# Ten pairs of gate blocks computed with seven block products instead of eight on half of the contraction

### Which function is being tuned?

```python
D_MODEL = 2048
SEQ = 256
DEPTH = 2
IN_WIDTHS = (ATTN_WIDTH, ATTN_WIDTH, ATTN_WIDTH, ATTN_WIDTH,      # 1536 each
             CONV_WIDTH, CONV_WIDTH, CONV_WIDTH, CONV_WIDTH,
             RET_WIDTH, RET_WIDTH, RET_WIDTH, RET_WIDTH,
             D_MODEL, D_MODEL, D_MODEL)                           # g_a, g_c, g_r

def hybrid_layer(x, pre_g, post_g, w_in, conv_w, conv_b, w_branch_a, w_branch_c, w_branch_r, w_out):
    h = rms_norm(x, pre_g)
    proj = h @ w_in
    (q_a, k_a, v_a, z_a, u_c, b_c, c_c, z_c,
     q_r, k_r, v_r, z_r, g_a, g_c, g_r) = jnp.split(proj, cuts, axis=-1)
    ...
    merged = (jax.nn.sigmoid(g_a) * (o_a @ w_branch_a)
              + jax.nn.sigmoid(g_c) * (o_c @ w_branch_c)
              + jax.nn.sigmoid(g_r) * (o_r @ w_branch_r))
    y = merged @ w_out
    return x + rms_norm(y, post_g)
```

### Which lines change?

Ten pairs of neighbouring gate blocks (in each layer one of attention, two of conv, two of retention) are computed differently on the first eight of their sixteen contraction tiles. There the product is seen as 2x2 blocks: two token tiles by two groups of four contraction tiles, times two groups of four contraction tiles by two column blocks. Instead of eight block products of 12 matmuls there are seven, which need sums of weight chunks (VectorE adds one raw chunk to another, four times for each pair), sums of token blocks (made once for each layer, split into sh_lead and sh_trail), and sums of results (copies of an accumulator by ScalarE, subtractions and additions into gates by VectorE, the sigmoid after them). Each product has its own weight operand, so its chunk is split for one token tile alone, in halves of 6 matmuls; the other eight contraction tiles go as before, and their halves stand between the products. The tail of conv goes gates 0 and 1, branches 0 and 1, gates 2 and 3, branches 2 and 3. There are five raw slots instead of four, given out by which one is free first, and to make room post_gain shares the memory of v_sb and q_sb (and is loaded later), prodT that of probsT. Below is the diff's core; the rest renames places, steps and semaphores to fit.

```diff
-RAW_SLOTS = 4
+RAW_SLOTS = 5
...
+PLAIN_TAIL = tuple(("gate", j) for j in range(OUT_BLOCKS)) + tuple(("branch", j) for j in range(OUT_BLOCKS))
+MIXED_TAIL = tuple((kind, j + i) for j in (0, 2) for kind in ("gate", "branch") for i in range(2))
+TAIL = {"attention": PLAIN_TAIL, "conv": MIXED_TAIL, "retention": PLAIN_TAIL}
+PAIRED_GATES = {"attention": (2,), "conv": (0, 2), "retention": (0, 2)}
...
+PRODUCTS = {"p1": ((0, 0), None), "q5": ((0, 0), (1, 0)), "p6": ((0, 0), (1, 1)), "p7": ((1, 0), (1, 1)),
+            "q3": ((1, 1), None), "p2": ((0, 1), None), "q4": ((0, 0), (0, 1))}
+PAIR_ORDER = ("p1", 0, "q5", 0, "p6", 0, "p7", 0, "q3", 1, "p2", 1, "q4", 1, 1)
+PAIR_CHUNK_ORDER = ((0, 0), (1, 0), (0, 2), (1, 1), (0, 3), (1, 2), (0, 1), (1, 3))
+SUM_AFTER = {"q5": "p1", "p6": "q5", "p7": "p6", "q4": "p2"}
...
+def layer_units():
+    units, n = [], 0
+    while n < NBLOCKS:
+        if n in PAIRS:
+            at = [2 * CHUNK, 2 * CHUNK]
+            for step in PAIR_ORDER:
+                if step in PRODUCTS:
+                    units += [(step, n, part) for part in range(CHUNK // HALF)]
+                else:
+                    units.append(("half", n + step, at[step]))
+                    at[step] += HALF
+            n += 2
+        else:
+            units += [("half", n, k) for k in range(0, BLOCKS[n][2], HALF)]
+            n += 1
+    return units
...
+FORMS = {"p6": 0, "q3": 1, "p7": 2, "q5": 3}
+FORM_STEPS = ("whole", "sums", "lead", "trail")
+FORMS_FROM = 2 * B
+PAIR_COPY_DUE = {UNIT_AT[kind, n, 1] + AHEAD: (kind, n) for n in PAIRS for kind in ("p1", "p6", "p7")}
+PAIR_REST_DUE = {UNIT_AT[kind, n, 1] + AHEAD + 1: (kind, n) for n in PAIRS for kind in ("p6", "p7")}
+SUM_DUE = {UNIT_AT[before, n, 1]: (kind, n) for n in PAIRS for kind, before in SUM_AFTER.items()}
...
-        prodT = sb("prodT", [P, HPB, 2 + SEQ])
         probs = sb("probs", [P, HPB, 3 * P])
         probsT = sb("probsT", [P, HPB, 3 * P])
+        prodT = probsT[:, :, 0:2 + SEQ]
+        sh_lead = sb("sh_lead", [P, len(FORMS), CHUNK, P], F32R)
+        sh_trail = sb("sh_trail", [P, len(FORMS), CHUNK, P], F32R)
...
+                    slot, _before, free_at = SLOT_OF[l, i]
+                    if free_at is not None:
+                        sp.wait_ge(*split_done(*free_at))
+                    elif i >= PIECES + 1:
+                        sp.wait_ge(*split_done(0, PIECES - 1))
...
-                pool.dma_start(post_gain[:, :], post_g[l:l + 1, :].to_broadcast((P, D_MODEL))).then_inc(post_gain_in, 16)
...
+                pool.dma_start(post_gain, post_g[l:l + 1, :].to_broadcast((P, D_MODEL))).then_inc(post_gain_in, 16)
...
+            def product(l, h, what, n, part):
+                slot = (l * HALVES + h) % SPLIT_SLOTS
+                p_step, q_step, again = STEP["pair", "p1", n], STEP["pair", "q5", n], False
+                if part == 0:
+                    if what == "p1":
+                        pe.wait_ge(*side_bank_free(l, p_step))
+                    elif what == "q5":
+                        pe.wait_ge(*side_bank_free(l, q_step))
+                        pe.wait_ge(form_trail, TILES * (l + 1))
+                    elif what in ("p6", "p7"):
+                        pe.wait_ge(pair_copied, 2 * pair_no(l, n) + 1 + (what == "p7"))
+                    elif what == "q3":
+                        pe.wait_ge(*bank_free(l, n + 1))
+                pe.wait_ge(*split_done(l, h))
+                if what in ("p1", "p6", "p7"):
+                    acc, again = side(l, p_step), what != "p1"
+                elif what == "q5":
+                    acc = side(l, q_step)
+                else:
+                    acc = {"q3": bank(n + 1, 0), "p2": bank(n, 0), "q4": bank(n, 1)}[what]
+                for i in range(HALF):
+                    k = HALF * part + i
+                    if what in FORMS:
+                        lead, trail = sh_lead[:, FORMS[what], k, :], sh_trail[:, FORMS[what], k, :]
+                    else:
+                        k_of, t = {"p1": (k, 0), "p2": (CHUNK + k, 0), "q4": (CHUNK + k, 1)}[what]
+                        lead, trail = hT_lead[:, k_of, tok(t)], hT_trail[:, k_of, tok(t)]
+                    wl = w_lead[:, slot, i * COLS:(i + 1) * COLS]
+                    wt = w_trail[:, slot, i * COLS:(i + 1) * COLS]
+                    opens = k == 0 and what in ("p1", "q5", "q3")
+                    closes = k == CHUNK - 1 and what != "q3"
+                    pe.matmul(acc[:, :], lead, wl, start=opens, stop=False, skip_group_check=again)
+                    pe.matmul(acc[:, :], lead, wt, start=False, stop=False, skip_group_check=again)
+                    last = pe.matmul(acc[:, :], trail, wl, start=False, stop=closes, skip_group_check=again)
+                last.then_inc(half_done, 1)
...
+                elif what in SUM_AFTER and part == 0:
+                    act.wait_ge(summed, len(SUM_AFTER) * pair_no(l, n) + list(SUM_AFTER).index(what) + 1)
...
+                elif kind == "gate" and n in PAIR_OF:
+                    act.wait_ge(*moved_out(l, n))
+                    for t in range(TILES):
+                        cols = slice(COLS * j, COLS * (j + 1))
+                        act.activation(gates[:, t, cols], gates[:, t, cols], ACT.Sigmoid,
+                                       scale=x_rstd[:, t:t + 1]).then_inc(gate_ready, 1)
...
+            def pair_copy(l, what, n):
+                mixer, j = BLOCKS[n][3][1], BLOCKS[n][3][3]
+                t, col = {"p1": (0, j), "p6": (0, j + 1), "p7": (1, j)}[what]
+                act.wait_ge(*done_product(l, what, n))
+                if what == "p1" and MIXERS.index(mixer) == 1:
+                    for i in range(2):
+                        act.wait_ge(*moved_out(l, branch_block(MIXERS[0], j + i)))
+                elif what == "p1" and mixer == MIXERS[0] and j == 0 and l > 0:
+                    act.wait_ge(residual_out, l * (16 * OUT_BLOCKS))
+                elif what == "p1" and MIXERS.index(mixer) == 2:
+                    act.wait_ge(*merged_tiles(l, TILES * (j + 2)))
+                dst = gates[:, t, COLS * col:COLS * (col + 1)]
+                step = STEP["pair", "p1", n]
+                copied = act.activation(dst, side(l, step)[:, :], ACT.Copy)
+                if what == "p7":
+                    copied.then_inc(drained[bank_no(l, step)], 1)
+                else:
+                    copied.then_inc(pair_copied, 1)
+            def form_lead_of(l):
+                act.wait_ge(form_summed, 5 * (l + 1))
+                for t in range(TILES):
+                    act.activation(sh_lead[:, 2 * t:2 * t + 2], forms[:, 2 * t:2 * t + 2], ACT.Copy).then_inc(form_lead, 1)
...
+            def chunk_sum(l, what, n):
+                into, added = [CHUNK_LIST.index((n + i, c)) for i, c in PRODUCTS[what]]
+                dst = raw[:, SLOT_OF[l, into][0], :]
+                dve.wait_ge(*split_done(l, UNIT_AT[SUM_AFTER[what], n, CHUNK // HALF - 1]))
+                dve.wait_ge(*chunk_landed(l, into))
+                dve.wait_ge(*chunk_landed(l, added))
+                dve.tensor_tensor(dst, dst, raw[:, SLOT_OF[l, added][0], :], ALU.add).then_inc(summed, 1)
+            def pair_rest_of(l, what, n):
+                j, p_step, q_step = BLOCKS[n][3][3], STEP["pair", "p1", n], STEP["pair", "q5", n]
+                t, col = {"p6": (0, j + 1), "p7": (1, j)}[what]
+                if what == "p6":
+                    dve.wait_ge(*done_product(l, "q5", n))
+                    dve.wait_ge(pair_copied, 2 * pair_no(l, n) + 2)
+                else:
+                    dve.wait_ge(*step_drained(l, p_step))
+                rest = dve.tensor_tensor(gates[:, t, COLS * (j + 1):COLS * (j + 2)], side(l, q_step)[:, :],
+                                         gates[:, t, COLS * col:COLS * (col + 1)], ALU.subtract)
+                if what == "p6":
+                    rest.then_inc(pair_rest, 1)
+                else:
+                    rest.then_inc(drained[bank_no(l, q_step)], 1)
+            def form_work(l, what):
+                f11, f12, f21, f22 = [forms[:, f] for f in range(len(FORMS))]
+                if what == "whole":
+                    for t in range(TILES):
+                        k = slice(0, 2 * CHUNK)
+                        dve.tensor_tensor(forms[:, 2 * t:2 * t + 2].rearrange("p f k s -> p (f k) s"),
+                                          hT_lead[:, k, tok(t)].bitcast(F32), hT_trail[:, k, tok(t)].bitcast(F32),
+                                          ALU.add).then_inc(form_summed, 1)
+                elif what == "sums":
+                    dve.wait_ge(form_summed, 5 * l + 2)
+                    dve.tensor_tensor(f22, f21, f22, ALU.subtract).then_inc(form_summed, 1)
+                    dve.tensor_tensor(f21, f11, f21, ALU.subtract)
+                    dve.wait_ge(form_summed, 5 * l + 3)
+                    dve.tensor_tensor(f11, f22, f11, ALU.subtract).then_inc(form_summed, 1)
```

(112 more changed lines are left out.)

169 lines of the change are left out of this document (94 added, 75 removed).

### What did one profiled run look like?

How to read it: one execution, slowest core, us unless ns; L and a number is a source line. 1 busy time by engine, 2 the same in 40 slices (tenths; PEclk the granted TensorE clock), 3 DMA queues, 4 the chain that set the end, 5 groups by cost and what they waited for, 6 DMA issues and landing times.

```text
span 2743.0 us, 30433 instructions
## 1 busy us (share of the span) xinstructions
PE 2732.6 (100%) x12264; PEld 2268.3 (83%) x12264; DVE 1924.2 (70%) x2558; ACT 1222.0 (45%) x1404; POOL 27.5 (1%) x35
## 2 busy tenths in 40 slices
PE   9999999999999999999999999999999999999998
PEld 7888888888888888888878888888888888888887
DVE  6788744777655898858567887457676558977584
ACT  6454544444443334444454545444444433434443
POOL 0000000000000000000000000000000000000000
PEclk9999999999999999999999999999999999999999
DMA  9555566565555555556575555555656565555563
GB/s 333 184 172 196 170 200 194 190 199 188 196 195 190 184 184 176 182 195 221 180 238 175 184 190 179 197 188 187 202 193 198 188 197 177 191 171 182 199 215 138
DMA packets 264732, 529.10 MB, mean 193 GB/s; under 512 B 8464, under 2 KB 8848, under 8 KB 264336
## 3 DMA queue, kind: packets, MB, share of 16 engines
q1 hardware_dynamic: 260976, 517.50, 57.4%
q10 hardware_dynamic: 2608, 4.78, 0.5%
q0 software_dynamic: 1008, 4.87, 0.5%
HBM read 522.94 MB, written 4.19 MB: 192 GB/s over the span
## 4 chain that ended last, share of the span: by engine, by line
PE 99%; DVE 0%; issue 0%; ACT 0%; DVEq 0%; POOL 0%; POOLq 0%
PE ps L651 32%; PE ps L652 32%; PE ps L653 32%; PE ps L586 0%; PE ps L606 0%; PE ps L604 0%; PE ps L603 0%; PE ps L582 0%; PE ps L567 0%; PE ps L587 0%; PE ps L581 0%; PE ps L669 0%; DVE gates L1183 0%; DVE w_trail L913 0%; DVEq L231 0%
## 5 line engine op out<-in xcount | busy, mean ns | idle before, releaser
L913 DVE TENSOR_TENSOR w_trail<-raw,w_lead 128x1024 fp32r<-128x1024 f32 x973 | 1188.7, 1225 | 763.8 <-ACT w_lead L723 754.4
L723 ACT ACTIVATE w_lead<-raw 128x1024 fp32r<-128x1024 f32 x973 | 1028.3, 1060 | 1394.1 <-PE ps L653 1387.3
L651 PE MATMUL ps<-w_lead,hT_lead 128*128 128x512 f32 x3328 | 1299.1, 390 | 0.8 <-issue 0.4
L653 PE MATMUL ps<-w_lead,hT_trail 128*128 128x512 f32 x3328 | 1295.2, 389 | 0.0
L652 PE MATMUL ps<-w_trail,hT_lead 128*128 128x512 f32 x3328 | 1295.1, 389 | 0.0
L651 PEld LDWEIGHTS ps<-w_lead,hT_lead 128*128 128x128 f32 x3328 | 625.0, 188 | 131.1 <-issue 2.2
L653 PEld LDWEIGHTS ps<-w_lead,hT_trail 128*128 128x128 f32 x3328 | 624.9, 188 | 130.0
L652 PEld LDWEIGHTS ps<-w_trail,hT_lead 128*128 128x128 f32 x3328 | 625.1, 188 | 128.4
L651 PE MATMUL ps<-w_lead,oT_lead 128*128 128x512 f32 x576 | 224.3, 389 | 0.0
L653 PE MATMUL ps<-w_lead,oT_trail 128*128 128x512 f32 x576 | 224.1, 389 | 0.0
L652 PE MATMUL ps<-w_trail,oT_lead 128*128 128x512 f32 x576 | 224.1, 389 | 0.0
(11 more groups left out here) (102 smaller groups left out, 781.7 us busy)
## 6 DMA issues: line engine op xcount, KB each, us to landing
raw<-w_in SPq DMA_DIRECT2D x381, 1024.0 KB, 5.1
raw<-w_out SPq DMA_DIRECT2D x32, 1024.0 KB, 5.0
raw<-w_branch_a SPq DMA_DIRECT2D x24, 1024.0 KB, 5.0
raw<-w_branch_c SPq DMA_DIRECT2D x24, 1024.0 KB, 5.0
raw<-w_branch_r SPq DMA_DIRECT2D x24, 1024.0 KB, 5.0
raw<-w_in SPq DMA_DIRECT2D x5, 512.0 KB, 5.0
gates<-x SPq DMA_DIRECT2D x4, 512.0 KB, 13.5
post_gain<-post_norm_g POOLq DMA_DIRECT2D x2, 1024.0 KB, 8.2
```

The source lines that it names most:

```text
L651: pe.matmul(acc, lead[:, k, tok(t)], wl, start=(k == 0), stop=False)
L653: last = pe.matmul(acc, trail[:, k, tok(t)], wl, start=False, stop=(k == BLOCKS[n][2] - 1))
L723: act.activation(w_lead[:, h % SPLIT_SLOTS, :], raw[:, i % RAW_SLOTS, part:part + HALF * COLS], ACT.Copy).then_inc(lead_ready, 1)
L913: dve.tensor_tensor(w_trail[:, s, :], raw[:, i % RAW_SLOTS, part:part + HALF * COLS], w_lead[:, s, :].bitcast(F32), ALU.subtract).then_inc ...
```

### What were the times without the change?

| | |
|---|---|
| median of 3 runs | 2745.49 us (2745.38 to 2746.4) |
| profiled execution, span | 2743.0 us |
| TensorE busy | 2732.6 us (100% of the span), 12264 matmuls |
| VectorE busy | 1924.2 us (70%) |
| ScalarE busy | 1222.0 us (45%) |
| DMA moved | 529.10 MB, mean 193 GB/s |
| chain that ended last | PE 99% |

### What did the forecast say?

The prediction took TensorE to bound the kernel before, with VectorE keeping up narrowly beside it. 2745.5 us less 27 us of matmuls plus 50 us of waits gave 2768.5 us; it predicted 2768 us, range 2729 to 2786 us.

### What happened to the run time?

The edit cost 2.4% of the run time.

The changed kernel takes 2811.3 us (median of four runs, 2809.88 to 2812.89) against 2745.5 us: a ratio of 1.0238, with a 95% interval of 1.0225 to 1.0252. It is slower by 66 us.

A forecast was written before the change was run, and what follows sets the result against it.

The forecast's parts named there:

- The saving: Ten pairs of gate blocks: twelve matmuls fewer each, 120 x 0.224 = 27 us, all on the path.
- VectorE as the limit in the tails: Per pair of gate blocks in the tails: VectorE gets 20.7 us more work, while TensorE needs only 40.3 us.
- a lead of about 7 us: VectorE's lead, bounded by four split slots: three units of 2.7 us less 1.06 us of ScalarE's copy.
- Where no side work falls: Conv's second pair: TensorE waits under 1 us.
- 50 us of waits: Tails of both layers: TensorE waits on VectorE 25 us for each layer, 50 us in all.
- well below its limit: ScalarE: gains six split copies and three bank copies per pair and still stays well below its limit.
- the count: Work against lead, unit by unit: waits of about 4 (attention), 6 and under 1 (conv), 14 us (retention) per layer.
- The other side: Tails: VectorE's lead absorbs most waits, only some 12 us are left, giving 2730 us; chance of faster 0.24.

### Why was the prediction right in its direction and too low in its price?

**What made the kernel slower.** TensorE does 120 matmuls less, worth 27.2 us, and loses 92.7 us in the tails, where it waits, mostly for weight splits, and runs at a lower clock behind some of the waits. The main cause is VectorE's 40 chunk sums of 2292 ns: with the sums cut to one column, and so left out of the products, and everything else kept, the kernel took 2763.8 instead of 2811.3 us, 47.5 us less. The second is the order of the queues of ScalarE and VectorE: with the sigmoids of the paired gates and each mixer's last out step (ScalarE's lead and VectorE's trail of oT) moved three units back (a unit is one half: 12 matmuls, or 6 in one of the seven products), all work kept, it took 2784.6 us, 26.7 us less. With both edits it took 2737.9 us, 73.4 us less, so the two add up almost exactly. The rest, 20.7 us by the spans, stays then; the pair's six more splits and its additions to the gates are what is left to cause it, which was argued and not tried by itself, and up to 2 us of it can be the start of the kernel, which differs from run to run.

**The saving.** Predicted: 120 matmuls of 0.224 us, 27 us, all on the path. It is right: branch stages give 0.2267 us for each, and with the sums cut to one column conv's second pair takes 40.80 us for its 180 matmuls, no more than they need.

**VectorE as the limit in the tails.** Predicted: 20.7 us more VectorE work for each pair, a chunk sum at 2.3 us, a lead of about 7 us, and waits where the side work of the mixers falls. The sum is 2.292 us, and the places are right: the stages between the tails lose nothing, retention loses most.

**Where no side work falls.** Predicted: under 1 us for conv's second pair. It lost 2.1 us of the 2.7 us that it saves. With pairs only at conv's and retention's second places the kernel took 2743.8 us, the same as before within the interval. A sum and three splits are 5.9 us of VectorE in a row for 5.4 us of TensorE, and an eviction of a branch block (2.6 us) comes just before. The lead is also shorter there than the prediction says. It took three units of 2.7 us, and idle work put on VectorE in the kernel before bears that out for halves of 12 matmuls: 7.3 us of it cost no wait, 8.5 us cost 1.4. But inside a pair two of three units are halves of 6 matmuls, so three units are 24 matmuls, 5.4 us, and less the copy of 1.06 us some 4.4 us, an estimate. What this shorter lead cost was not tried by itself. So the change had next to nothing to win at its best places either.

**The step that failed: 50 us of waits.** The prediction priced the waits as VectorE's work less TensorE's time and the lead, and put ScalarE aside as "well below its limit". The loss was 92.7 us. By stages of the first layer (attention's pair, conv's first, conv's second, retention's two) the count said waits of 4, 6, under 1 and 14 us; TensorE's waits over 0.4 us came to 4.3, 7.7, 1.4 and 16.2 us, and the loss to 9.7, 12.0, 2.1 and 23.1 us. So the waits were near the count. That is luck in part, as the count put one cause of waits aside: without it, as measured below, they come to 45 us. And it had no term for what is lost beside the waits. Two terms were missing.

The first is the order of the queues. ScalarE is busy for 46% of the span and holds the splits up all the same, because its next lead stands behind an instruction that waits for VectorE. In the changed kernel, between retention's two pairs (timeline; idle and releaser in brackets):

```profile
1196.46 2.29 DVE L1163 TENSOR_TENSOR raw<-raw 128x2048 f32<-128x2048 f32 x1
...
1198.67 1.28 DVE L1262 TENSOR_TENSOR gates<-ps,gates 128x512 f32<-128x512 f32 x2
1199.99 1.33 ACT L955 ACTIVATE gates<-gates,stat 128x512 f32<-128x512 f32 x2 [6.21 <-DVE gates L1262]
1201.23 1.99 ACT L928 ACTIVATE w_lead<-raw 128x1024 fp32r<-128x1024 f32 x2
1202.30 2.36 DVE L1153 TENSOR_TENSOR w_trail<-raw,w_lead 128x1024 fp32r<-128x1024 f32 x2 [2.35 <-ACT w_lead L928]
1203.67 0.77 PE L854 MATMUL ps<-w_lead,hT_lead 128*128 128x512 f32 x1 [5.47 <-DVE w_trail L1153]
```

VectorE adds, ScalarE takes the sigmoid, then writes the lead, then VectorE the trail, and then TensorE goes on: four steps one after the other, in which VectorE, the busier of the two, is idle for 2.35 us. Before the change the gates went from the accumulator through ScalarE alone. With the sigmoids of the paired gates alone moved back the kernel took 2804.2 us, 7.1 us less; the other 19.6 us came when the out steps were moved too. One of those, in conv's first pair of the changed kernel:

```profile
733.62 1.29 DVE L1397 TENSOR_TENSOR probs<-qT,kT 128x512 f32<-128x512 f32 x2
734.34 1.23 ACT L1026 ACTIVATE oT_lead<-probs 128x512 fp32r<-128x512 f32 x2 [5.14 <-DVE probs L1397]
...
735.96 3.88 ACT L928 ACTIVATE w_lead<-raw 128x1024 fp32r<-128x1024 f32 x4
...
738.32 0.50 PE L854 MATMUL ps<-w_lead,hT_lead 128*128 128x512 f32 x1 [3.41 <-DVE w_trail L1153]
```

Four leads for splits stand behind the out step. Conv's out steps waited for VectorE in the kernel before as well, up to 2.9 us, at no cost to TensorE. The move shifts work in both queues, and what each of them had in the 19.6 us was not separated. The Trainium skill, on the page "TensorE: Matmul & The Clock Gate", section "Architectural detail: the array is 16× 32×32, not 1× 128×128", says of ScalarE's and VectorE's queues that they are strictly first in, first out; by that rule a later due place is the cure, and the run with the moved places, 26.7 us faster, agrees. Counting only when VectorE was idle during TensorE's waits hides this: it was idle for 10.4 of the 63.6 us. The idle time of VectorE ahead of those waits, while TensorE still lives on its lead, is not in that count; the run with the moved places is the measure of both.

The second is the clock. Behind some of the waits the granted clock fell to 0.50, the lower of its two levels, 1.2 GHz. TensorE waited 2.84 us and then ran three matmuls in 1.28 us, 0.427 us each instead of 0.227 (changed kernel, attention's pair; in lines left out lie the two matmuls between each of these; last the window that shows the granted clock):

```profile
340.20 0.79 PE L854 MATMUL ps<-w_lead,hT_lead 128*128 128x512 f32 x1 [2.84 <-DVE w_trail L1153]
...
341.64 0.63 PE L854 MATMUL ps<-w_lead,hT_lead 128*128 128x512 f32 x1
...
342.92 0.63 PE L854 MATMUL ps<-w_lead,hT_lead 128*128 128x512 f32 x1
...
340.00:345.00 5.00, 4.80 (x11) 3.79 (x12) 2.79 (x5) 2.76 (x4) 0.00 (x0) 0.50 0.65 211
```

The Trainium skill, same page, section "Wait — 56ns, not 53.3ns?", gives 426.7 ns from start to start for 512 columns on the cold array, and the trace agrees; for the warm one it gives 215.7 ns, where this kernel shows 226.7 ns, and the measurement decides. Idle work put on VectorE in the kernel before did the same (one run): behind waits of 3.5 us and more the clock fell, behind 1.4 us it did not, and 14.9 us came on top of 38.9 us of waiting. In the changed kernel the mean clock went from 0.999 to 0.989; that is 28 us of the span, waits at the low clock included. Of the 92.7 us lost 60.5 are TensorE's waits and 32 are spent while it counts as busy. Most of the 32 is the clock: 149 matmuls start over 0.33 us after the one before with no wait between, against 21 in the kernel before, and 128 more at 0.2 us each are 26 us, an estimate.

With the order mended and the sums whole, TensorE's waits grew by 45.1 us over the kernel before (55.5 us outside busy instead of 10.4) and 22 us more went while it was busy:

```profile
span 2783.0 us, 30613 instructions
...
PE 2727.5 (98%) x12144; PEld 2251.9 (81%) x12144; DVE 2129.5 (77%) x2736; ACT 1297.3 (47%) x1498; POOL 28.8 (1%) x34
```

So the 50 us of the count come near to what VectorE's load does in waits alone. Missing were the waits that the order of the queues adds and the time that follows all of them at a low clock.

**The other side.** The case for a faster kernel was that most waits would be absorbed by the lead, 2730 us. With the sums whole and the order mended it is still 2784.6 us, so it was far off. With ten pairs the time came under that of before, 2746.2 us beside it, only when the sums were left out as well, 2737.9 us.

### What carries over to other kernels?

Fewer matmuls are worth nothing where the operand preparation of the other engines has no room: here seven products for eight save 2.7 us of TensorE for each pair and ask 7.4 us of splits and 9.2 us of sums from VectorE, and even the pairs in quiet places came out even. Where a step of one engine waits for another, put it later in the queue, behind the work that feeds the critical engine: three units later won 7.1 us for the sigmoids, which the change had turned into a handoff, and 19.6 us more for the out steps, whose wait had been harmless until the queues filled. When units get shorter, count the lead anew: the same four slots hold fewer us of work. Price a wait of TensorE by more than its length, since where the clock falls behind it the matmuls that follow take 0.427 us instead of 0.227.

### What was not expected of the hardware?

The clock did not fall behind every long wait. In the changed kernel it was 1.00 around a wait of 2.2 us (1139 to 1145 us) and 0.77 from 1180 to 1185 us around a wait of 3.29 us; with the sigmoids and out steps moved back and all work kept the same wait of 3.29 us was followed by a window at 1.00, while one of 2.85 us in attention's pair was followed by 0.50. The same places differ too: a wait of 2.25 us, harmless in the changed kernel, is followed by a window at 0.66 there, and so is the wait of 3.27 us of the second layer, the twin of the harmless one (windows of the run with both moves):

```profile
340.00:345.00 5.00, 4.37 (x10) 3.47 (x11) 4.89 (x6) 1.38 (x2) 0.00 (x0) 0.50 0.63 206
...
1135.00:1140.00 5.00, 5.00 (x21) 4.32 (x20) 5.00 (x8) 0.82 (x2) 0.00 (x0) 0.66 0.00 0
...
1175.00:1180.00 5.00, 1.96 (x9) 1.63 (x10) 4.87 (x8) 2.95 (x3) 0.00 (x0) 1.00 0.16 31
1180.00:1185.00 5.00, 4.80 (x21) 3.66 (x20) 4.88 (x7) 3.19 (x3) 0.00 (x0) 1.00 1.01 379
...
2565.00:2570.00 5.00, 5.00 (x17) 3.94 (x16) 4.83 (x9) 1.06 (x1) 0.00 (x0) 0.66 0.95 324
```

So the length of a wait alone does not tell whether the clock falls behind it; what else decides was not tried.
